# Down projection of a hybrid decoder layer: weight, residual and gain loads moved from GpSimd's DMA queue to SyncE's, and four final norms one step earlier

## The chip, the cores and the metric

One Trainium2 chip, one of its cores. A time is the device time of one execution in microseconds (us). The engines are TensorE (PE, with its weight loads as PEld), VectorE (DVE), ScalarE (ACT), GpSimd (POOL) and SyncE (SP), which only issues DMAs. POOL can issue DMAs too, by a software queue of its own (q0 in the profile); SP's go through the hardware queue (q1).

## The reference, cut to what matters

One decoder layer on 1024 tokens of width 1024, in float32: adaLN conditioning, sliding-window attention and gated linear attention side by side, an output projection, then the MLP and a last RMSNorm:

```python
h = rms_norm(x) * (1.0 + scale2) + shift2
x = x + gate2 * (jnp.square(jax.nn.relu(h @ w_mlp_in[l])) @ w_mlp_out[l])
return rms_norm(x) * final_norm_g
```

`w_mlp_in` is 1024 x 4096 and `w_mlp_out` is 4096 x 1024. The change touches only the second product, hidden (1024 x 4096) times `w_mlp_out`, and what follows it.

## The kernel before, in words

The whole layer is written by hand, engine by engine, with semaphores between the engines. Before the stage in question come the conditioning, the input projection, both attention groups, the output projection and the up projection of the MLP; the down projection begins at 802.4 us.

Both MLP products are computed by a Strassen-like scheme (seven products of sums of quarters in place of eight). The up projection therefore leaves seven forms of the hidden activations, which are written to DRAM (`hidden_forms`, line 483). Float32 accuracy comes from splitting each operand into a high part (`fp32r`, rounded by ScalarE) and a low part (the rest, by VectorE), with three matmuls hi·hi, hi·lo, lo·hi for each product.

The down projection has seven products (`DN_P1, DN_P2, DN_P6, DN_P5, DN_P7, DN_P4, DN_P3`, in this order) of four steps each: 28 steps, numbered n = 0 to 27, where n = 4 x (place of the product) + q. So step 16 is the first of `DN_P7`, step 20 the first of `DN_P4`, step 24 the first of `DN_P3`. For step n:

- SP loads the hidden form, 1 MB in two DMAs (`dn_h_load(n)`, line 510), into `hid_raw[n % 2]`, once VectorE has split off the low part of hidden form n-2.
- ScalarE makes `hid_hi` and `dn_hi` (`down_hi(n)`, lines 2000 and 2012) once PE has ended step n-2.
- VectorE makes `hid_lo` and `dn_lo` (`down_lo(n)`, lines 1569 and 1572). Each adds one to `s_dlo`, which stands at 2n+2 when step n is ready.
- PE then runs 48 matmuls (line 1044). It waits only for `s_dlo` and for the accumulator banks.

The weights of the down projection live in four places. `dn_c` (1 MB for each q) is loaded by SP during the last part of the up projection. `dn_a` and `dn_b` (together 2 MB for each q, `dn_ab_load`) are loaded once, and `down_sums(q)` turns the three in place into the sums that products P6, P5 and P7 need. `dn_ring` is a ring of two buffers of 1 MB (`dn_ring_load(r)`, r = 0 to 11), used by P2, P4 and P3: load r overwrites a buffer whose last reader is named in the code:

```python
step = (NQ * DN_P2, NQ * DN_P4, NQ * DN_P3)[(r - 2) // NQ] + (r - 2) % NQ
pool.wait_ge(s_dlo, 2 * step + 2)
```

so ring load 6 waits until step 20 is ready, load 7 until step 21 is, and so on to load 11 and step 25. The residual `x1` (4 MB in eight DMAs) lies where `dn_a` was, and is loaded back from DRAM once `dn_a` has been read for the last time (`dn_lo` of step 15).

All of `dn_a`, `dn_b`, `dn_ring`, `x1` and the gain of the last norm are loaded by POOL, which does nothing else in this stage. SP carries the hidden forms and the output.

The end: the last product's four banks are added to `x1` (`last_add`), one row tile of 128 tokens each, with a norm for each tile: a sum of squares on ScalarE (line 2060), a variance, a root, three Newton operations and a scaling by VectorE (line 1640). Row tiles 4 to 7 are complete one product earlier, and their norms are done on the way, at n = 26 in the code of both engines. Whatever an engine is given stands in one row: an instruction that waits holds up all that follows it on its engine.

Of the kernel before, what the change touches and what calls it, by code (L numbers as in the profile page):

```python
# [151 lines left out]
def build(nc, x, c, w_ada, b_ada, w_in, w_gate_up, b_gate, gla_norm_g, attn_sinks, rel_bias,  # L152
# [180 lines left out]
    s_dn_ab, s_dn_c = s_ada_w, s_ada_first[0:NQ]  # L333
# [8 lines left out]
    s_x1_back = (s_ada_b, s_wg)  # L342
# [11 lines left out]
    AB_FIRST = 16 * 4 * KT // 4  # L354
    BACK_FIRST = (32, 16)
# [19 lines left out]
    with block:  # L375

        @block.sync
        def _(sp):
# [135 lines left out]
            def dn_c_load(q):  # L514
                for k in range(2):
                    sp.dma_start(dn_c[:, q, 2 * k:2 * k + 2, :],
                                 w_down_d[0, q][:, 2 * k:2 * k + 2, 0:HALF]).then_inc(s_dn_c[q], 16)

            for u in range(NU):
# [6 lines left out]
                if u == NU - 1:  # L526
                    dn_h_load(0)
                    sp.wait_ge(s_prod, 14 * u + 2 * UP_P5 + 2)
                    dn_c_load(0)
                    dn_c_load(1)  # L530
                    dn_h_load(1)
                hid_store_ready(HID_22, u)
                if u == NU - 1:
                    sp.wait_ge(s_prod, 14 * u + 2 * UP_P7 + 2)
                    dn_c_load(2)
                    dn_c_load(3)
# [3 lines left out]
            for n in range(2, NS):  # L540
                dn_h_load(n)
            for t in (4, 5, 6, 7, 0, 1, 2, 3):
# [6 lines left out]
        def _(pool):  # L549
# [37 lines left out]

            def dn_load(dst, block_of, q, landed):
                j, l = block_of
                for k in range(2):  # L590
                    pool.dma_start(dst[:, 2 * k:2 * k + 2, :],
                                   w_down_d[j, q][:, 2 * k:2 * k + 2, l * HALF:(l + 1) * HALF]).then_inc(landed, 16)

            def dn_ring_load(r):

                q = r % NQ
                if r >= 2:
                    step = (NQ * DN_P2, NQ * DN_P4, NQ * DN_P3)[(r - 2) // NQ] + (r - 2) % NQ
                    pool.wait_ge(s_dlo, 2 * step + 2)
                dn_load(dn_ring[r % 2], ((1, 0), (1, 0), (1, 1))[r // NQ], q, s_dn_ring[r % 2])  # L600

            def dn_ab_load(q):
                dn_load(dn_a[:, q], (0, 1), q, s_dn_ab[q])
                dn_load(dn_b[:, q], (1, 1), q, s_dn_ab[q])

            def residual_again(*tiles):
                for t in tiles:
                    pool.dma_start(x1[:, t, :], x1_rows[:, t, :]).then_inc(s_x1_back[t // 4], 16)
# [15 lines left out]
            pool.dma_start(gain[:, :], final_norm_g.rearrange("(a d) -> a d", a=1).broadcast_to([P, D]))\  # L624
                .then_inc(s_gfin, 16)
            for r in range(6, 3 * NQ):
                dn_ring_load(r)
# [462 lines left out]
        def _(v):  # L1090
# [517 lines left out]
            def down_sums(q):  # L1608

                x, y, z = dn_a[:, q, :, :], dn_b[:, q, :, :], dn_c[:, q, :, :]  # L1610
                v.wait_ge(s_dn_ab[q], AB_FIRST + 64)
# [40 lines left out]
            for n in range(1, NS):  # L1652
# [11 lines left out]
                if n == 17:  # L1664
                    v.wait_ge(s_x1_back[0], BACK_FIRST[0] + 64)
# [9 lines left out]
                if n == 21:  # L1675
                    v.wait_ge(s_x1_back[1], BACK_FIRST[1] + 64)
# [5 lines left out]
                if n == 26:  # L1682
# [422 lines left out]
```

## Time and profile before

| | us |
|---|---|
| median of 3 runs (1124.06 to 1130.21) | 1129.14 |
| time of the profiled execution | 1129.14 |
| its span in the trace | 1127.3 |
| PE busy, share of the span | 1043.6 (93%) |
| DVE busy | 703.1 (62%) |
| ACT busy | 462.9 (41%) |
| POOL busy | 94.3 (8%) |
| DMA data moved | 163.17 MB, of it 42.51 MB by POOL's queue |

The span runs from the first to the last instruction of the trace, and the rest of the time, 1.84 us, lies around it. PE is the busy engine; its share of the chain that ended last is 49% by the page's own accounting, nearly all in the two MLP products (lines 1025 and 1044). The down projection takes the stretch from 802.4 to 1113.9 us, and the end of the kernel the 13 us after it.

### The profile page before, as it was taken

What the parts mean: (1) busy time and instruction counts of PE and PEld (TensorE: products, weight loads), DVE (VectorE), ACT (ScalarE), POOL (GpSimd) and SP (SyncE); (2) the same over time, 40 slices, a digit from 0 to 9 for tenths busy, and PEclk for the clock granted to TensorE, in tenths of its full rate; (3) what the DMA queues carried; (4) which work ended last, traced back from release to release, by engine and by line L of the source; (5) the groups of instructions that cost most, each with busy time, mean ns of one, the idle gap of its engine ahead of it and who ended that gap; (6) DMA issues with size and microseconds to landing.
All of it is one profiled execution on the core that took longest, in us unless ns stands there. A gap on an engine that the chain in (4) does not pass through costs nothing.

```text
span 1127.3 us, 12722 instructions
## 1 busy us (share of the span) xinstructions
PE 1043.6 (93%) x4963; PEld 834.7 (74%) x4963; DVE 703.1 (62%) x895; ACT 462.9 (41%) x717; POOL 94.3 (8%) x119
## 2 busy tenths in 40 slices
PE   1699999989999999866999999999989999999995
PEld 1578884866666788755888888888878888888884
DVE  6766753688778443695556465554537944377667
ACT  1641001257767301663454545544433324324242
POOL 0002210022322200000000000000132000001100
PEclk9999998999999999997999999999989999999998
DMA  9928731010001522306434453325897332454623
GB/s 355 290 62 301 248 137 38 0 38 1 1 1 39 167 58 75 149 1 205 168 131 144 164 176 131 126 100 213 307 375 269 142 112 98 164 205 149 219 80 149
DMA packets 87618, 163.17 MB, mean 145 GB/s; under 512 B 15267, under 2 KB 36236, under 8 KB 87564
## 3 DMA queue, kind: packets, MB, share of 16 engines
q1 hardware_dynamic: 75740, 119.90, 30.7%
q0 software_dynamic: 11824, 42.51, 10.5%
q8 instruction: 39, 0.64, 0.2%
q14 instruction: 15, 0.12, 0.0%
HBM read 124.63 MB, written 37.76 MB: 144 GB/s over the span
## 4 chain that ended last, share of the span: by engine, by line
PE 49%; DVE 4%; ACT 2%; issue 1%; DMA 1%; SPq 0%; ACTq 0%; DVEq 0%
PE bank L1025 25%; PE bank L1044 23%; DVE x L1640 1%; DMA hid_raw<-hidden_forms 1%; DVE dn_lo L1572 0%; ACT fin_junk L2060 0%; ACT hid_hi L2000 0%; DVE x L1649 0%; DVE out L1647 0%; DVE h_lo L1482 0%; DVE h_T L1486 0%; DVE hid_lo L1569 0%; DVE h L1486 0%; DVE h_lo_T L1482 0%; ACT h_hi_T L1943 0%
## 5 line engine op out<-in xcount | busy, mean ns | idle before, releaser
L1044 PE MATMUL bank<-dn_hi,hid_hi 128*128 128x512 f32 x448 | 175.7, 392 | 3.5 <-DVE dn_lo L1572 3.5
L1044 PE MATMUL bank<-dn_lo,hid_hi 128*128 128x512 f32 x448 | 175.5, 392 | 0.0
L1044 PE MATMUL bank<-dn_hi,hid_lo 128*128 128x512 f32 x448 | 175.3, 391 | 0.0
L1569 DVE TENSOR_TENSOR hid_lo<-hid_raw,hid_hi 128x2048 fp32r<-128x2048 f32 x28 | 64.1, 2289 | 116.6 <-ACT hid_hi L2000 116.6
L2000 ACT ACTIVATE hid_hi<-hid_raw 128x2048 fp32r<-128x2048 f32 x28 | 53.6, 1915 | 171.0 <-PE bank L1044 155.3
L1025 PE MATMUL bank<-h_hi_T,up_hi 128*128 128x512 f32 x256 | 101.5, 396 | 18.5 <-issue 9.6
L780 PE MATMUL bank<-w_hi,act_hi 128*128 128x512 f32 x256 | 102.4, 400 | 0.9 <-DVE w_lo L1109 0.9
L1025 PE MATMUL bank<-h_lo_T,up_hi 128*128 128x512 f32 x256 | 101.1, 395 | 0.0
L1044 PEld LDWEIGHTS bank<-dn_hi,hid_hi 128*128 128x128 f32 x448 | 84.8, 189 | 21.8 <-DVE dn_lo L1572 3.9
L1025 PE MATMUL bank<-h_hi_T,up_lo 128*128 128x512 f32 x256 | 100.8, 394 | 0.0
L1442 DVE TENSOR_TENSOR up_lo<-up_raw,up_hi 128x1024 fp32r<-128x1024 f32 x48 | 58.7, 1223 | 66.7 <-ACT up_hi L1905 66.7
L780 PE MATMUL bank<-w_hi,act_lo 128*128 128x512 f32 x256 | 99.9, 390 | 0.0
L780 PE MATMUL bank<-w_lo,act_hi 128*128 128x512 f32 x256 | 99.8, 390 | 0.0
L1044 PEld LDWEIGHTS bank<-dn_hi,hid_lo 128*128 128x128 f32 x448 | 84.8, 189 | 17.7
L1044 PEld LDWEIGHTS bank<-dn_lo,hid_hi 128*128 128x128 f32 x448 | 84.8, 189 | 17.6
L1905 ACT ACTIVATE up_hi<-up_raw 128x1024 fp32r<-128x1024 f32 x48 | 50.6, 1057 | 92.5 <-PE bank L1025 64.3
L1714 ACT ACTIVATE w_hi<-raw 128x2048 fp32r<-128x2048 f32 x13 | 24.9, 1915 | 141.7 <-PE bank L650 92.5
L1025 PE MATMUL bank<-h_hi,up_hi 128*128 128x512 f32 x192 | 75.0, 391 | 1.9 <-DVE h_lo L1482 1.9
L1025 PE MATMUL bank<-h_hi,up_lo 128*128 128x512 f32 x192 | 74.7, 389 | 0.0
L1025 PE MATMUL bank<-h_lo,up_hi 128*128 128x512 f32 x192 | 74.7, 389 | 0.0
L1025 PEld LDWEIGHTS bank<-h_hi_T,up_hi 128*128 128x128 f32 x256 | 49.0, 191 | 30.2 <-issue 20.0
L650 PE MATMUL bank<-act_hi,w_hi 128*128 128x512 f32 x160 | 63.4, 396 | 0.4 <-issue 0.4
(225 smaller groups left out, 1890.8 us busy)
## 6 DMA issues: line engine op xcount, KB each, us to landing
hidden_forms<-hid SPq DMA_DIRECT2D x56, 512.0 KB, 3.3
hid_raw<-hidden_forms SPq DMA_DIRECT2D x56, 512.0 KB, 4.5
ada_w<-in_w_ada POOLq DMA_DIRECT2D x32, 512.0 KB, 6.8
up_raw<-in_w_mlp_in SPq DMA_DIRECT2D x32, 512.0 KB, 6.3
dn_ring<-in_w_mlp_out POOLq DMA_DIRECT2D x24, 512.0 KB, 4.9
raw<-in_w_in SPq DMA_DIRECT2D x36, 256.0 KB, 4.8
ada_w_first<-in_w_ada SPq DMA_DIRECT2D x8, 1024.0 KB, 10.5
dn_t<-in_w_mlp_out POOLq DMA_DIRECT2D x16, 512.0 KB, 6.7
```

What stands on the lines that cost most here:

```text
L650: mm = pe.matmul(bank[2 * half + m][:, :], w, act(b)[:, k, half * HALF:half * HALF + HALF], start=(n == 0), stop=(n == 3 * KT - 1))
L780: mm = pe.matmul(b, tok_act(i, 4 * part + k, t), wsl(j, s % 2)[:, k * HALF:(k + 1) * HALF], start=(part == 0 and n == 0), stop=(part == 1 ...
L1025: mm = pe.matmul(b, (up_hi, up_lo)[x][f % 4][:, k, m * P:(m + 1) * P], (h_hi, h_lo)[y][name][:, k, :], start=(UP_STARTS[i] and n == 0), st ...
L1044: mm = pe.matmul(b, (hid_hi, hid_lo)[x][n % 2][:, k, t * P:(t + 1) * P], (dn_hi, dn_lo)[y][n % 2][:, k, :], start=(first and i == 0), stop ...
L1442: v.tensor_tensor(up_lo[f % 4][:, :, :], up_form(f), up_hi[f % 4][:, :, :], ALU.subtract).then_inc(s_wlo, 1)
L1569: v.tensor_tensor(hid_lo[n % 2][:, :, :], hid_raw[n % 2][:, :, :], hid_hi[n % 2][:, :, :], ALU.subtract)\
L1640: v.scalar_tensor_tensor(x1[:, t, :], x1[:, t, :], rstd[:, i:i + 1], gain[:, :], ALU.mult, ALU.mult)\
L1714: a.activation(w_hi[:, par, :], raw[:, par, :], ACT.Copy).then_inc(s_hi, 1)
L1905: a.activation(up_hi[f % 4][:, :, :], up_form(f), ACT.Copy).then_inc(s_whi, 1)
L2000: a.activation(hid_hi[n % 2][:, :, :], hid_raw[n % 2][:, :, :], ACT.Copy).then_inc(s_dhi, 1)
```

## The change

All DMAs that POOL issued in the down projection are now issued by SP, in one row with the loads of the hidden forms. Ring loads 0 and 1 stand behind the first hidden load of the new row (step 2) and no longer at the end of the up projection; `dn_a` and `dn_b` come in four portions between the hidden loads 2 to 6; the residual comes back as a whole, with the gain behind it, between hidden loads 15 and 16; ring loads 4 to 11 stand one behind each hidden load 18 to 25. Their waits are those of before. The norms of row tiles 4 to 7 stand at n = 25 and no longer at n = 26 in the code of VectorE and ScalarE. Semaphores for the landings are renamed and counted anew.

```diff
@@ sync @@
+            def dn_ring_load(r):
+
+                q = r % NQ
+                if r >= 2:
+                    step = (NQ * DN_P2, NQ * DN_P4, NQ * DN_P3)[(r - 2) // NQ] + (r - 2) % NQ
+                    sp.wait_ge(s_dlo, 2 * step + 2)
+                dn_load(dn_ring[r % 2], ((1, 0), (1, 0), (1, 1))[r // NQ], q, s_dn_ring[r % 2])
...
-            for n in range(2, NS):
+
+            sp.wait_ge(s_prod, 14 * NU)
+            dn_h_load(2)
+            dn_ring_load(0)
+            dn_ring_load(1)
+            for form in range(NP):
+                sp.wait_ge(s_hid_out[form], 16 * NU)
+
+            def dn_ab_load(q):
+                dn_load(dn_a[:, q], (0, 1), q, s_dn_a[q])
+                dn_load(dn_b[:, q], (1, 1), q, s_dn_b[q])
+
+            dn_ab_load(0)
+            dn_h_load(3)
+            dn_ab_load(1)
+            for n in range(4, NS):
                 dn_h_load(n)
+                if n in (4, 6):
+                    dn_ab_load(n // 2)
+                if 6 <= n < 8:
+                    dn_ring_load(n - 4)
+                if n == NQ * DN_P5 + 3:
+                    sp.wait_ge(s_dlo, 2 * (NQ * DN_P5 + 4))
+                    for t in range(NT):
+                        sp.dma_start(x1[:, t, :], x1_rows[:, t, :]).then_inc(s_x1[t // 4], 16)
+                    sp.dma_start(gain[:, :], final_norm_g.rearrange("(a d) -> a d", a=1).broadcast_to([P, D]))\
+                        .then_inc(s_gfin, 16)
+                if NQ * DN_P4 - 2 <= n < NS - 2:
+                    dn_ring_load(4 + n - (NQ * DN_P4 - 2))
...
@@ gpsimd @@
-            pool.wait_ge(s_prod, 14 * NU)
-            dn_ring_load(0)
-            dn_ring_load(1)
-            for form in range(NP):
-                pool.wait_ge(s_hid_out[form], 16 * NU)
-            for q in range(NQ):
-                pool.wait_ge(s_dlo, 2 * q + 4)
-                dn_ab_load(q)
-            for r in range(2, 6):
-                dn_ring_load(r)
-            pool.wait_ge(s_dlo, 2 * (NQ * DN_P5 + 4))
-            residual_again(0, 1, 2, 3)
-            pool.wait_ge(s_dlo, 2 * (NQ * DN_P7 + 2))
-            residual_again(4, 5, 6, 7)
...
-            for r in range(6, 3 * NQ):
-                dn_ring_load(r)
...
@@ vector, and in the same way scalar @@
-                if n == 26:
+                if n == 25:
```

SP around the residual, before (hidden loads 15, 16 and 17; `hid_raw` is the buffer, `down_lo` the semaphore `s_dlo`):

```order
L510 DMA hid_raw1_105<-hidden_forms 128x2x512 [waits down_lo,hidden_form_out2]
L510 DMA hid_raw1_105<-hidden_forms 128x2x512
L510 DMA hid_raw0_104<-hidden_forms 128x2x512 [waits down_lo,hidden_form_out4]
L510 DMA hid_raw0_104<-hidden_forms 128x2x512
L510 DMA hid_raw1_105<-hidden_forms 128x2x512 [waits down_lo,hidden_form_out4]
L510 DMA hid_raw1_105<-hidden_forms 128x2x512
```

The same place in the changed kernel (L507 is the hidden load, L570 the residual, L571 the gain):

```order
L507 DMA hid_raw1_105<-hidden_forms 128x2x512 [waits down_lo,hidden_form_out2]
L507 DMA hid_raw1_105<-hidden_forms 128x2x512
L570 DMA x1_125<-x1_rows 128x1024 [waits down_lo]
L570 DMA x1_125<-x1_rows 128x1024 x7
L571 DMA gain_124<-in_final_norm_g 128x1024
L507 DMA hid_raw0_104<-hidden_forms 128x2x512 [waits down_lo,hidden_form_out4]
L507 DMA hid_raw0_104<-hidden_forms 128x2x512
```

Nine DMAs, and a wait for the end of `dn_lo` of step 15, now stand ahead of hidden load 16.

POOL's row before, with ring loads 6, 7 and 8 behind the gain:

```order
L624 DMA gain_124<-in_final_norm_g 128x1024
L591 DMA dn_ring0_117<-in_w_mlp_out 128x2x512 [waits down_lo]
L591 DMA dn_ring0_117<-in_w_mlp_out 128x2x512
L591 DMA dn_ring1_118<-in_w_mlp_out 128x2x512 [waits down_lo]
L591 DMA dn_ring1_118<-in_w_mlp_out 128x2x512
```

SP's row in the changed kernel from hidden load 20 on, with ring loads 6 and 7 (L514):

```order
L507 DMA hid_raw0_104<-hidden_forms 128x2x512 [waits down_lo,hidden_form_out5]
L507 DMA hid_raw0_104<-hidden_forms 128x2x512
L514 DMA dn_ring0_117<-in_w_mlp_out 128x2x512 [waits down_lo]
L514 DMA dn_ring0_117<-in_w_mlp_out 128x2x512
L507 DMA hid_raw1_105<-hidden_forms 128x2x512 [waits down_lo,hidden_form_out5]
L507 DMA hid_raw1_105<-hidden_forms 128x2x512
L514 DMA dn_ring1_118<-in_w_mlp_out 128x2x512 [waits down_lo]
L514 DMA dn_ring1_118<-in_w_mlp_out 128x2x512
```

The ring load that waits for step 20 now stands ahead of hidden load 21, the one that waits for step 21 ahead of hidden load 22, and so on to step 25 and hidden load 26.

ScalarE near the end, before (L2000 and L2012 are `down_hi`, L2060 the squares of row tiles 4 to 7):

```order
L2000 ACTIVATE hid_hi0_106<-hid_raw0_104 128x2048 [waits down_step,down_hidden_landed0]
L2012 ACTIVATE dn_hi0_110<-dn_ring0_117 128x2048 [waits down_ring_landed0]
L2000 ACTIVATE hid_hi1_107<-hid_raw1_105 128x2048 [waits down_step,down_hidden_landed1]
L2012 ACTIVATE dn_hi1_111<-dn_ring1_118 128x2048 [waits down_ring_landed1]
L2060 ACTIVATE fin_junk_123,small_156<-x1_125 128x1024 [waits down_x1] x4
```

VectorE at the same place in the changed kernel (L1561 and L1564 are `down_lo(26)`, L1633 the first scaling):

```order
L1561 TENSOR_TENSOR hid_lo0_108<-hid_raw0_104,hid_hi0_106 128x2048 [waits down_hi]
L1564 TENSOR_TENSOR dn_lo0_112<-dn_ring0_117,dn_hi0_110 128x2048 [waits down_hi]
L1627 TENSOR_SCALAR small_156<-small_156 128x1 [waits squares,final_gain_landed]
L1627 TENSOR_SCALAR small_156<-small_156 128x1 [waits squares] x3
L1111 TENSOR_TENSOR small_156<-small_156 128x1 [waits root]
L1112 TENSOR_TENSOR small_156<-small_156 128x1 [waits vector_own]
L1113 TENSOR_SCALAR small_156<-small_156 128x1 [waits vector_own]
L1114 TENSOR_TENSOR small_156<-small_156 128x1 [waits vector_own]
L1633 SCALAR_TENSOR_TENSOR x1_125<-x1_125,small_156,gain_124 128x1024 [waits rms]
```

On both engines the split of step 27 now stands behind the four norms, which before stood behind it.

## Rows read from the trace of the kernel before

**Rows 1.** Windows: busy us of each engine, PE clock, DMA share, GB/s.

```profile
800.00:900.00 100.00, 96.49 (x413) 79.29 (x412) 68.49 (x35) 36.38 (x24) 20.30 (x28) 0.97 0.79 287
```

**Rows 2.** Waits of PE from 740 us on: total, times, longest.

```profile
PE bank L1044 <- DVE dn_lo L1572: 3.5, 1, 3.5
```

**Rows 3.** The chain that ended last: start, duration, what.

```profile
812.55 0.36 SPq L483
...
813.01 0.51 SPq L510
...
813.57 7.70 DMA hid_raw<-hidden_forms
821.29 1.93 ACT hid_hi L2000
...
827.86 264.33 PE bank L1044 x1152
```

**Rows 4.** Windows of 1 us around two waits of PE; the clock follows POOL.

```profile
824.00:825.00 1.00, 0.34 (x2) 0.00 (x0) 1.00 (x1) 1.00 (x2) 0.00 (x0) 1.00 1.03 389
...
827.00:828.00 1.00, 0.14 (x1) 0.14 (x1) 1.00 (x2) 1.00 (x1) 0.00 (x0) 0.61 1.01 377
...
834.00:835.00 1.00, 1.00 (x6) 0.82 (x5) 0.00 (x0) 0.00 (x0) 0.69 (x1) 0.97 1.04 383
...
486.00:487.00 1.00, 0.00 (x0) 0.00 (x0) 1.00 (x2) 0.61 (x1) 0.00 (x0) 1.00 0.00 0
```

**Rows 5.** Tile hid_raw, 778 to 784.9 us: issue ns, first and last issue; landing.

```profile
L510 SPq DMA_DIRECT2D hid_raw<-hidden_forms x4: 467/673/969, 779.0 to 783.8; - x4
...
DMA to landing us min/median/max: 5.0/7.5/9.8
```

**Rows 6.** Tile x_in: eight loads of 512 KB in a row on SP.

```profile
L420 SPq DMA_DIRECT2D x_in<-in_x x8: 630/1233/1315, 14.4 to 22.6; - x8
...
DMA to landing us min/median/max: 15.1/15.8/16.0
```

**Rows 7.** Tile hid_raw, 950 to 956.5 us: one pair with nothing beside it.

```profile
L510 SPq DMA_DIRECT2D hid_raw<-hidden_forms x2: 360/416/472, 955.1 to 955.5; - x2
...
DMA to landing us min/median/max: 3.6/4.0/4.5
```

**Rows 8.** The page, DMA issues: size, median us to landing.

```profile
hidden_forms<-hid SPq DMA_DIRECT2D x56, 512.0 KB, 3.3
```

**Rows 9.** Timeline of POOL: start, us, what, idle before and its releaser.

```profile
968.47 2.14 POOL L608 DMA_DIRECT2D x<-x_rows  x4 [84.92 <-DVE dn_lo L1572]
...
1023.25 1.45 POOL L591 DMA_DIRECT2D dn_ring<-in_w_mlp_out  x2 [30.44 <-DVE dn_lo L1572]
```

**Rows 10.** Timeline of ACT: hi parts of steps 4, 16, 17 and 27, squares.

```profile
842.03 1.92 ACT L2000 ACTIVATE hid_hi<-hid_raw 128x2048 fp32r<-128x2048 f32 x1 [13.43 <-PE bank L1044]
...
972.59 1.92 ACT L2000 ACTIVATE hid_hi<-hid_raw 128x2048 fp32r<-128x2048 f32 x1 [7.16 <-PE bank L1044]
...
983.47 1.92 ACT L2000 ACTIVATE hid_hi<-hid_raw 128x2048 fp32r<-128x2048 f32 x1 [7.16 <-PE bank L1044]
...
1092.27 1.92 ACT L2000 ACTIVATE hid_hi<-hid_raw 128x2048 fp32r<-128x2048 f32 x1 [7.16 <-PE bank L1044]
...
1095.89 1.04 ACT L2060 ACTIVATE fin_junk<-x 128x1024 f32<-128x1024 f32 x1
```

**Rows 11.** Timeline of DVE: lo parts of steps 15, 20, 27; norms and additions.

```profile
965.87 2.28 DVE L1572 TENSOR_TENSOR dn_lo<-dn_t,dn_hi 128x2048 fp32r<-128x2048 f32 x1
...
1020.52 2.28 DVE L1572 TENSOR_TENSOR dn_lo<-dn_ring,dn_hi 128x2048 fp32r<-128x2048 f32 x1
...
1096.42 2.28 DVE L1572 TENSOR_TENSOR dn_lo<-dn_ring,dn_hi 128x2048 fp32r<-128x2048 f32 x1
...
1107.18 1.28 DVE L1640 SCALAR_TENSOR_TENSOR x<-x,small,gain 128x1024 f32<-128x1024 f32 x1
...
1109.71 0.69 DVE L1647 TENSOR_TENSOR out<-bank,gate 128x512 f32<-128x512 f32 x1
```

More of the change, by code:

```diff
@@ L512, in dn_h_load, with dn_load @@
                         .then_inc(s_dn_h[n % 2], 16)
-            def dn_c_load(q):
+            def dn_load(dst, block_of, q, landed):
+                j, l = block_of
                 for k in range(2):
-                    sp.dma_start(dn_c[:, q, 2 * k:2 * k + 2, :],
-                                 w_down_d[0, q][:, 2 * k:2 * k + 2, 0:HALF]).then_inc(s_dn_c[q], 16)
+                    sp.dma_start(dst[:, 2 * k:2 * k + 2, :],
+                                 w_down_d[j, q][:, 2 * k:2 * k + 2, l * HALF:(l + 1) * HALF]).then_inc(landed, 16)
+            def dn_ring_load(r):
[4 more added lines that the diff above has]
+                dn_load(dn_ring[r % 2], ((1, 0), (1, 0), (1, 1))[r // NQ], q, s_dn_ring[r % 2])
             for u in range(NU):
@@ L528, in _ @@
                     sp.wait_ge(s_prod, 14 * u + 2 * UP_P5 + 2)
-                    dn_c_load(0)
-                    dn_c_load(1)
+                    for q in range(2):
+                        dn_load(dn_c[:, q], (0, 0), q, s_dn_c[q])
                     dn_h_load(1)
@@ L534, in _ @@
                     sp.wait_ge(s_prod, 14 * u + 2 * UP_P7 + 2)
-                    dn_c_load(2)
-                    dn_c_load(3)
+                    for q in range(2, NQ):
+                        dn_load(dn_c[:, q], (0, 0), q, s_dn_c[q])
                 hid_store_ready(HID_12, u)
             hid_sums_store(NU - 1)
-            for n in range(2, NS):
-                dn_h_load(n)
+            sp.wait_ge(s_prod, 14 * NU)
[11 more added lines that the diff above has]
+            for n in range(4, NS):
+                dn_h_load(n)
+                if n in (4, 6):
[10 more added lines that the diff above has]
+                    dn_ring_load(4 + n - (NQ * DN_P4 - 2))
             for t in (4, 5, 6, 7, 0, 1, 2, 3):
@@ L586, in _ @@
                 pool.tensor_tensor(silu_g[:, :], g_copy[:, :], silu_g[:, :], ALU.mult).then_inc(s_sg, 1)
[L588 to L608, printed above, removed]
-            pool.wait_ge(s_prod, 14 * NU)
-            dn_ring_load(0)
-            dn_ring_load(1)
-            for form in range(NP):
-                pool.wait_ge(s_hid_out[form], 16 * NU)
-            for q in range(NQ):
-                pool.wait_ge(s_dlo, 2 * q + 4)
-                dn_ab_load(q)
-            for r in range(2, 6):
-                dn_ring_load(r)
-            pool.wait_ge(s_dlo, 2 * (NQ * DN_P5 + 4))
-            residual_again(0, 1, 2, 3)
-            pool.wait_ge(s_dlo, 2 * (NQ * DN_P7 + 2))
-            residual_again(4, 5, 6, 7)
-            pool.dma_start(gain[:, :], final_norm_g.rearrange("(a d) -> a d", a=1).broadcast_to([P, D]))\
-                .then_inc(s_gfin, 16)
-            for r in range(6, 3 * NQ):
-                dn_ring_load(r)
         @block.tensor
@@ L1610, in down_sums @@
                 x, y, z = dn_a[:, q, :, :], dn_b[:, q, :, :], dn_c[:, q, :, :]
-                v.wait_ge(s_dn_ab[q], AB_FIRST + 64)
+                v.wait_ge(s_dn_a[q], FIRST + 32)
+                v.wait_ge(s_dn_b[q], FIRST + 32)
                 v.tensor_tensor(y, y, x, ALU.subtract).then_inc(s_dsum, 1)
@@ L2075, in _ @@
                     down_hi(n + 1)
-                if n == 26:
+                if n == 25:
                     for i in range(4):
```

9 lines of the change are left out of this document (3 added, 6 removed).

## The prediction, made before the changed kernel was run

> **What bounds the kernel now.** I read the windows by stage first: between 800 and 900 us PE is busy for 96.5 of 100 us at a mean clock of 0.97, so one stretch there holds all that can be won inside the stage [rows 1]. The waits of PE name it: one wait of 3.5 us, for `dn_lo` [rows 2]. The chain of waits says where: the last store of hidden sums is issued at 812.55, hidden load 2 at 813.01, its data lands at 821.27 (813.57 + 7.70), the split of step 2 takes until 827.86, and from there PE runs 24 steps without a gap until 1092.19 [rows 3]. From landing to the first matmul are 6.6 us. Step 1 had ended at 824.3. The 1-us windows show the price of that wait: PE goes on at the lower of its two clock levels (0.5, 1.2 GHz) and is back at 2.4 GHz near 834 [rows 4]. A step at full clock takes 983.47 - 972.59 = 10.88 us [rows 10]; step 2 took 842.0 - 827.86 = 14.1, so the clock cost 3.3. A wait of about 1 us at 486 left the clock at 1.00 [rows 4].
>
> After 1092 us the timelines of ScalarE and VectorE end the kernel: the norms of row tiles 4 to 7 begin at 1095.89 and hold VectorE until 1108.46, then it adds and scales the last four tiles to the end [rows 10, 11].
>
> **How fast one row of DMAs lands.** All that follows rests on this. In a burst of eight DMAs of 512 KB on SP, the first was issued at 779.0 and landed after 5.0 us (784.0), the last at 783.8 after 9.8 (793.6): 9.6 us for seven distances, 1.37 each, in the order of issue [rows 5]. Eight loads of rows of x, issued from 14.4 to 22.6, landed after 15.1 to 16.0: from 29.5 to 38.6, 1.30 each [rows 6]. An idle queue lands its first DMA after 3.6 us and the second 4.9 after the first was issued [rows 7]. I take 1.33 us for each further DMA of 512 KB.
>
> The Trainium skill (page "DMA: Bandwidth & Descriptors", section "Bandwidth") puts the HBM limit of one core at about 358 GB/s; by that a DMA of 512 KB would take 1.46 us, and the forecast would be some 5 us later (an estimate from that figure: 0.13 more for each of 38 landings on the path). Rows 5 and 6 show 383 and 403 GB/s, so the trace is faster than that limit.
>
> **Head of the stage (steps 2 and 3).** POOL's ring loads 0 and 1 no longer run while the last stores are written, so a store lands 3.3 us after its issue [rows 8], the last one at 815.9. Hidden load 2 is two DMAs behind it: 815.9 + 2.7 = 818.5, or 817.9 if the queue were idle [rows 7]. With 818.2, PE starts step 2 at 824.8, 0.5 us after step 1, and the clock should stay. That gains 3.0 of the wait and 3.3 of clock. What is late next is hidden load 3: ahead of it stand ring loads 0 and 1 and the first portion of `dn_a`/`dn_b`, eight DMAs, which with its own two makes 10 x 1.33 = 13.3 us, landing at 831.5. Step 3 can start at 838.1, while step 2 ends at 824.8 + 10.9 = 835.7: a wait of 2.4. Step 3 started at 842.0 before [rows 10]. Net gain 3.9 us. Bounds: 6.3 if load 3 is in time, 0.6 if the clock falls in the wait of 2.4. Hidden load 4 lands six DMAs later, at 839.5, and is needed 6.6 before step 3 ends at 849.0: in time.
>
> **The residual (step 16).** `dn_lo` of step 15 ends at 968.15 [rows 11]; POOL started the residual there, beside the hidden loads, which were already under way [rows 9]. Now hidden load 16 stands behind this wait, eight residual DMAs and the gain. Its second DMA is the eleventh: 968.2 + 3.6 + 10 x 1.3 = 984.8; ready 6.6 later, at 991.4. PE ends step 15 at 983.4 [rows 10]. Wait 7.9 us, and I add the 3.3 of clock that 3.5 us of waiting cost at 827: **+11.2**. Bounds: 0, if the hidden load passes the residual; 7.9 + 0.7 + 3.3 = 12 with 1.37 a DMA.
>
> **The ring (steps 22 to 26).** Before, hidden load n+1 was issued a whole step ahead and the ring load beside it. Now ring load 6 waits until step 20 is ready and hidden load 21 is issued behind it, so the two halves form a loop: step n ready, four DMAs land (3.6 + 3 x 1.33 = 7.6), split of step n+1 (6.6 to the matmul, as in rows 3), step n+1 ready. One turn takes 14.15 us, against 10.88 for a step of PE. Step 20 is ready at 1022.8 [rows 11], and six turns later, at 1022.8 + 84.9 = 1107.7, step 26, which PE could have started at 1092.2 [rows 10]. The first turn still fits its slack, the second costs 2.5, each further one 3.3: 15.5 us in all. PE's clock doesn't enter here: at the lower level a step takes 10.9 + 3.3 = 14.1, which fits in a turn. Bounds: 0 if hidden loads don't queue behind ring loads (a turn of 4.9 + 6.6 = 11.5 stays in the slack); 18 with turns of 14.6.
>
> **The end (norms one step earlier).** Left alone this edit would win: VectorE started its second last addition at 1109.71 although that bank was full at 1103.1 + 5.4 = 1108.5, so 1.3 us. But step 26 is late. ScalarE starts the squares 2.8 us before the step's split ends (1095.89 against 1098.70); from there to the end of the four scalings are 12.6 us (to 1108.46) [rows 10, 11]. With step 26: 1104.9 + 12.6 = 1117.5, and only then comes the split of step 27 on VectorE, two operations of 2.28: 1122.1. PE ends step 26 at 1118.6 and waits 3.5 more. The second bank of step 27 is full at 1127.5; VectorE took it up at 1109.8 before; what follows, 17.5 us to the end of the span, is the same. So from the ring on **+17.7**, of which 15.5 is the ring. If the clock falls in this last wait, the banks come up to 3.3 later; I put 2.0.
>
> **Costed at nothing.** The renamed semaphores; SP's issues (0.36 to 0.5 us each [rows 5, 7], below the 1.33 that a landing takes); POOL's empty row, which nothing waits for. Ring loads 2 to 5 wait for steps 4 to 7, and each has more than a step until its data is read, in SP's row too.
>
> **Sum.** Span 1127.3 - 3.9 + 11.2 + 17.7 + 2.0 = 1154.3. The profiled execution had 1.84 us around its span and was itself the median, 1129.14. Forecast **1156 us**, 2.4% slower.
>
> **Rivals.**
>
> *Nothing queues behind anything* (faster). If a hidden load's data passes older DMAs of its queue, the three waits don't form. Then the head gains 6.3, the end 1.3: 1121.5 us. The Trainium skill ("DMA: Bandwidth & Descriptors", section "Queues, rings and completion order") says that data descriptors carry no barrier, so a later DMA's data may be written before an earlier one's. Rows 5 and 6 speak against passing at this size: eight landings in order at equal distance, the last one 9.8 us after its issue where an idle queue gives 3.6 to 4.5. Chance 0.07. It decides as soon as a hidden load issued behind four DMAs lands within 5 us.
>
> *Only the residual hurts*: the ring's turn stays under 10.9 plus its slack, since the ring load's four halves overlap more than in a saturated queue. -3.9 + 11.2 - 1.3: 1135 us. For it: the pair alone lands in 4.9. Against it: four DMAs at the rate of rows 6 take 5.2 us, and the 2.3 that an idle queue adds ahead of them (3.6 - 1.3) makes the turn 14.1 again. Chance 0.1.
>
> *The change does nothing*, because SP's row runs far enough ahead: 1129. Against it the waits in the row itself: the residual and each ring load wait for a step that is only just ready. Chance 0.03.
>
> *More waits than I count*: the clock falls at step 3 too and at every late step, and turns take 14.6: +3.3 + 2.7 + 1.3, 1163 us. For it: PE's wait before the fall at 827 was 3.5, and those of the ring are 3.3. Chance 0.15.
>
> *Forecast as worked out*: 0.65.
>
> **How the numbers follow.** The forecast's own range is 1149 to 1161 (head 0.6 to 6.3, end with and without the clock, 14.0 to 14.4 a turn). The range that holds 8 in 10 reaches towards both neighbours: 1140 to 1164. A change under 0.5% (5.6 us) is what a measurement of this kernel can't tell from none. Faster by more: 0.07, the first rival. Within: 0.05, the third rival and what lies beside it. Slower: 0.88.
>
> **What would show it.** In the profile after: waits of PE at line 1044's matmuls for `dn_lo`, one near 2 us at step 3, one of 7 to 9 us near 980, four or five of 3 us from about 1055 on; windows around the large wait with the clock at 0.5; the issue of hidden load 16 behind the residual, landing 13 us or more after its issue; POOL without any DMA in this stage. The 3.5 us wait at 824 must be gone. The forecast is wrong if PE has no wait at step 16, or if `dn_lo` of steps 22 to 26 come closer together than 13 us.

## The result, and the profile after

The changed kernel took 1162.9 us (median of 4 runs, 1160.86 to 1168.81) against 1129.09 us of the kernel before on the same chip (4 runs, 1124.06 to 1130.21). The ratio is 1.032 [1.029, 1.035]: 3.2% slower, where 2.4% were forecast. The profiled execution had a span of 1164.5 us, against 1127.3 before and 1154.3 forecast, so 10.2 us have to be explained beside the 27.0 that were foreseen. With the 1.8 us that lie around a span, this execution took about 1166.3 us, some 3.4 more than the median of its kernel; the sums below are of this one execution.

The page shows the move of the loads first (queue, kind: packets, MB, share of 16 engines). In the matmuls of the down projection it shows where PE stood idle (busy us and mean ns, then idle before and its releaser).

```profile
span 1164.5 us, 12725 instructions
PE 1054.9 (91%) x4963; PEld 840.4 (72%) x4963; DVE 703.4 (60%) x895; ACT 463.1 (40%) x717; POOL 60.7 (5%) x70
...
q0 software_dynamic: 4768, 16.82, 4.2%
...
L1036 PE MATMUL bank<-dn_hi,hid_hi 128*128 128x512 f32 x448 | 180.0, 402 | 29.6 <-DVE dn_lo L1564 29.6
```

GpSimd's own queue is down from 42.51 MB to 16.82. The bytes are the same (163.18 MB for 163.17), and so is the work of the engines. But PE now waits 29.6 us for `dn_lo`, where it waited 3.5 [rows 2]. The waits of PE from 740 us on (in total, times, longest) are nine in place of one:

```profile
PE bank L1036 <- DVE dn_lo L1564: 29.6, 9, 9.5
```

The windows of the kernel after spread them over the stage (columns as in [rows 1]); the last four are three windows of 1 us behind the waits before steps 2, 3 and 16, and one of 15 us over one turn of the ring.

```profile
800.00:900.00 100.00, 94.95 (x410) 77.81 (x410) 66.12 (x34) 35.97 (x24) 0.00 (x0) 0.98 0.76 271
900.00:1000.00 100.00, 90.48 (x390) 74.43 (x389) 44.56 (x23) 34.58 (x22) 0.00 (x0) 0.95 0.39 141
1000.00:1100.00 100.00, 90.44 (x380) 73.37 (x379) 56.05 (x28) 28.45 (x18) 0.00 (x0) 0.94 0.34 119
...
829.00:830.00 1.00, 1.00 (x6) 0.83 (x5) 0.00 (x0) 0.00 (x0) 0.00 (x0) 1.00 1.06 391
...
844.00:845.00 1.00, 1.00 (x4) 0.81 (x3) 0.00 (x0) 0.88 (x1) 0.00 (x0) 0.50 1.06 389
996.00:997.00 1.00, 1.00 (x4) 0.81 (x3) 1.00 (x1) 0.20 (x1) 0.00 (x0) 0.50 1.06 412
...
1068.00:1083.00 15.00, 13.54 (x49) 10.71 (x50) 11.22 (x6) 3.72 (x2) 0.00 (x0) 0.84 0.39 140
```

The stretch from 800 to 900 us, which lost 3.5 us of PE before [rows 1], now loses 5.05, and the two after it 9.5 each. The DMA engines are no busier in the last two than before (share 0.39 and 0.34; before it was 0.40 and 0.42, and windows with a full queue show 1.06): they had room. The experiments below show that it is the order of the loads that costs. The timeline of SP shows that order. Columns are start, duration of the whole group, line and transfer; a group of loads that spans steps is long because of the waits inside it (`dn_t` is here `dn_a` and `dn_b`).

```profile
810.88 3.96 SPq L480 DMA_DIRECT2D hidden_forms<-hid  x4
814.96 1.75 SPq L507 DMA_DIRECT2D hid_raw<-hidden_forms  x2
816.76 2.54 SPq L514 DMA_DIRECT2D dn_ring<-in_w_mlp_out  x4
819.87 2.73 SPq L514 DMA_DIRECT2D dn_t<-in_w_mlp_out  x4
822.70 2.90 SPq L507 DMA_DIRECT2D hid_raw<-hidden_forms  x2
...
970.67 4.61 SPq L570 DMA_DIRECT2D x<-x_rows  x8
975.32 0.58 SPq L571 DMA_DIRECT2D gain<-in_final_norm_g  x1
976.00 18.07 SPq L507 DMA_DIRECT2D hid_raw<-hidden_forms  x6
...
1037.77 0.89 SPq L514 DMA_DIRECT2D dn_ring<-in_w_mlp_out  x2
1038.75 0.93 SPq L507 DMA_DIRECT2D hid_raw<-hidden_forms  x2
1052.57 0.89 SPq L514 DMA_DIRECT2D dn_ring<-in_w_mlp_out  x2
```

From 1037.77 on every ring load starts within 0.1 us of a step becoming ready, and the hidden load of the next step starts 1 us later. The loop of the prediction is there. The chain of waits runs through it (start, duration, what):

```profile
824.44 11.54 DMA hid_raw<-hidden_forms
...
842.50 121.62 PE bank L1036 x528
...
976.65 12.21 DMA hid_raw<-hidden_forms
...
995.38 24.70 PE bank L1036 x96
...
1039.21 6.86 DMA hid_raw<-hidden_forms
1046.09 1.93 ACT hid_hi L1993
1048.04 2.29 DVE hid_lo L1561
1050.34 2.21 DVE dn_lo L1564
1054.01 7.55 DMA hid_raw<-hidden_forms
...
1124.16 4.16 ACT fin_junk L2053 x8
...
1138.84 2.21 DVE dn_lo L1564
1141.09 5.77 PE bank L1036 x24
```

Before, this chain was PE without a gap from 827.86 on [rows 3]. Now it goes load, split, load, split from 1039 us until step 26. The split of step 27 ends at 1141.05, behind the norms, whose squares now end at 1128.32.

The ring loads have kept their waits. The other loads haven't, though the section on the change says that all did: `dn_a` and `dn_b` stood behind waits for steps 1 to 4 on GpSimd and have none of their own now, and the second half of the residual waited for step 17 and now goes with the first, behind step 15. So part of the change is when loads start, and not only the row that they stand in.

Readiness of steps (end of `dn_lo`), read off VectorE's timelines, is the yardstick for what follows. In the turns of the ring, where each step is late, PE's clock has no part in it:

| step | 1 | 2 | 3 | 15 | 16 | 20 | 21 | 22 | 23 | 24 | 25 | 26 | 27 |
|---|---|---|---|---|---|---|---|---|---|---|---|---|---|
| before | 807.8 | 827.8 | 832.2 | 968.1 | 979.0 | 1022.8 | 1033.8 | 1044.3 | 1055.4 | 1066.1 | 1077.0 | 1087.8 | 1098.7 |
| after | 809.7 | 828.1 | 842.4 | 970.6 | 995.3 | 1037.7 | 1052.5 | 1068.0 | 1082.7 | 1097.8 | 1112.6 | 1126.9 | 1141.0 |

### The profile page after: what moved, and what is told of

The parts are those of the page before. It is cut to its first block, busy times and chain, and to the rows that moved or that the text cites. A ratio compares the mean times of both kernels' runs of the same rounds, so it can differ in the third digit from the quotient of the medians.

```text
span 1164.5 us, 12725 instructions
## 1 busy us (share of the span) xinstructions
PE 1054.9 (91%) x4963; PEld 840.4 (72%) x4963; DVE 703.4 (60%) x895; ACT 463.1 (40%) x717; POOL 60.7 (5%) x70
## 2 busy tenths in 40 slices
DMA packets 92739, 163.18 MB, mean 140 GB/s; under 512 B 15267, under 2 KB 36236, under 8 KB 92684
## 3 DMA queue, kind: packets, MB, share of 16 engines
q0 software_dynamic: 4768, 16.82, 4.2%
## 4 chain that ended last, share of the span: by engine, by line
PE 38%; DVE 8%; DMA 6%; ACT 3%; SPq 2%; issue 2%; ACTq 0%; DVEq 0%
PE bank L1017 25%; PE bank L1036 13%; DMA hid_raw<-hidden_forms 6%; DVE dn_lo L1564 2%; DVE hid_lo L1561 2%; ACT hid_hi L1993 2%; DVE x L1633 1%; SPq L514 1%; SPq L507 1%; SPq L570 0%; ACT fin_junk L2053 0%; DVE h_lo L1474 0%; DVE h_T L1478 0%; DVE x L1623 0%; DVE out_u L1621 0%
## 5 line engine op out<-in xcount | busy, mean ns | idle before, releaser
L1036 PE MATMUL bank<-dn_hi,hid_hi 128*128 128x512 f32 x448 | 180.0, 402 | 29.6 <-DVE dn_lo L1564 29.6
L1036 PE MATMUL bank<-dn_lo,hid_hi 128*128 128x512 f32 x448 | 178.5, 398 | 0.0
L1036 PE MATMUL bank<-dn_hi,hid_lo 128*128 128x512 f32 x448 | 178.3, 398 | 0.0
L1561 DVE TENSOR_TENSOR hid_lo<-hid_raw,hid_hi 128x2048 fp32r<-128x2048 f32 x28 | 64.1, 2291 | 147.2 <-ACT hid_hi L1993 147.2
```

The costliest lines, as they stand in the source:

```text
L1036: mm = pe.matmul(b, (hid_hi, hid_lo)[x][n % 2][:, k, t * P:(t + 1) * P], (dn_hi, dn_lo)[y][n % 2][:, k, :], start=(first and i == 0), stop ...
L1561: v.tensor_tensor(hid_lo[n % 2][:, :, :], hid_raw[n % 2][:, :, :], hid_hi[n % 2][:, :, :], ALU.subtract)\
```

## The experiments

Theory A is the prediction's mechanism: what stands ahead of a hidden load in SP's row, waits included, holds it back, at three places (head, residual, ring), and each costs what it costs alone. The rivals were that it is the queue that matters and not the order (SP's queue slower than two queues side by side), that another edit of the change costs the rest, and, for the excess over the forecast, that one landing costs more than 1.33 us. Times are medians, with the interval of the ratio to the kernel before (1128.47, 1128.56, 1128.27 and 1127.43 us in the four batches).

### The ring loads back on GpSimd (a_ring_pool)

Ring loads 6 to 11 go to GpSimd again, with their waits; the rest is as changed.

```diff
-                if NQ * DN_P4 - 2 <= n < NS - 2:
+                if NQ * DN_P4 - 2 <= n < NQ * DN_P4:
                     dn_ring_load(4 + n - (NQ * DN_P4 - 2))
...
+            for r in range(6, 3 * NQ):          # on pool, each with its old wait
```

> Changed kernel, but ring loads 6 to 11 go back to GpSimd's queue with the waits they have. Theory (loop through SP's row): in the trace of the changed kernel step 26 is ready at 1126.9 and could have started at 1107.2 without the late hidden loads, and the second bank of step 27 fills at 1146.9 in place of 1123.5, so the time falls by about 23 us, to 1140 us, and the steps 21 to 26 are ready 10.9 us apart. Rival (the bytes, not the row: ring and hidden loads share the same bandwidth whichever queue issues them): steps stay some 14 to 15 us apart and the time stays within 3 us of 1163.

Measured: 1139.13 us, ratio 1.011 [1.009, 1.014]. PE's waits fell from nine to three:

```profile
PE bank L1045 <- DVE dn_lo L1573: 12.1, 3, 9.3
```

Steps 20 to 26 became ready 10.5 to 11.1 us apart, the pace of PE. The turn of the ring is thereby the largest part of the loss, 23.8 us of 33.8 by the medians.

### The residual back on GpSimd (a_resid_pool)

```diff
-                if n == NQ * DN_P5 + 3:
-                    sp.wait_ge(s_dlo, 2 * (NQ * DN_P5 + 4))
-                    for t in range(NT):
-                        sp.dma_start(x1[:, t, :], ...)
+            pool.wait_ge(s_dlo, 2 * (NQ * DN_P5 + 4))
+            for t in range(NT):
+                pool.dma_start(x1[:, t, :], ...)
```

> Changed kernel, but the eight residual loads and the gain go back to GpSimd's queue, all of them at the end of the low split of step 15. Theory (hidden load 16 stands behind nine DMAs in one queue): the wait of PE before step 16, 9.5 us, and the 3 us of lower clock behind it go, so 1150 to 1151 us. Rival (4.5 MB at once would delay the hidden load from any queue): a wait of several us stays before step 16, and the time falls by less than 5 us, to 1158 or more.

Measured: 1151.36 us, ratio 1.022 [1.020, 1.025], 11.5 less than the changed kernel. The waits of PE, and POOL's timeline between 800 and 1000 us:

```profile
PE bank L1036 <- DVE dn_lo L1564: 19.3, 9, 4.0
...
966.85 4.26 POOL L617 DMA_DIRECT2D x<-x_rows  x8 [591.77 <-DVE dn_lo L1564]
```

All eight residual loads leave at once here, behind step 15 as in the changed kernel, but beside the hidden load and not ahead of it. PE has no wait at step 16, and none longer than 4.0 anywhere, so it isn't the earlier start of the second half that costs. The ring's turns stayed at 14.4 to 15.2 us. Taken off one at a time the two places give 23.8 + 11.5 = 35.3 us, against 33.8 for the whole change: they are its loss, and the medians show nothing that the head adds. The 1.5 us too many are within their scatter. No run takes both off and leaves the head as it is.

### The order in SP's row alone (a_hidden_first)

The two experiments above changed queue and order together. This one keeps every load on SP and puts ring loads 6 to 11 behind the hidden load of the next step.

```diff
-                if NQ * DN_P4 - 2 <= n < NS - 2:
-                    dn_ring_load(4 + n - (NQ * DN_P4 - 2))
+                if n in (18, 19):
+                    dn_ring_load(n - 14)
+                if 21 <= n < 27:
+                    dn_ring_load(n - 15)
```

> Changed kernel, but each of ring loads 6 to 11 stands behind the next hidden load in SP's row, not ahead of it; all else as changed. Theory (a loop by order in the row): same as giving them back to GpSimd, 1139 to 1141 us, steps 21 to 26 ready 10.9 us apart. Rival (one queue can't carry both in a step): steps 13 us or more apart, 1150 us or more.

Measured: 1138.74 us, ratio 1.009 [1.006, 1.012], the same as with the ring on GpSimd (1139.13). Steps 20 to 26 became ready 10.5 to 11.1 us apart. Waits of PE, and the last long piece of its chain:

```profile
PE bank L1038 <- DVE dn_lo L1566: 13.9, 3, 9.1
...
993.44 128.25 PE bank L1038 x552
```

From step 16 on PE runs without a gap, with all loads in one queue. That settles the rival for the ring: one queue is wide enough, and the order in it was the cost. For the residual the same is shown by `sp_reordered` below, in one go with other edits.

### How much one DMA in the turn costs (a_ring_one, a_ring_four)

`a_ring_one` loads only the first half of ring loads 6 to 11; half of the weights of six steps are then not loaded, so it computes with old ones. `a_ring_four` adds two DMAs of the same size to each, into a buffer that nothing reads any more.

```diff
+                halves = 2 if r < 6 else 1          # a_ring_one
...
+                    if n >= NQ * DN_P4:             # a_ring_four
+                        dn_load(dn_b[:, 2], (1, 0), 0, s_spare)
```

> Changed kernel with only the first half of each of ring loads 6 to 11 (one DMA in place of two), so half of the weights of six steps is not loaded. Theory: a turn shrinks by one landing, 14.9 to 13.5 us, 8 us in six turns, 1155 us. Rival (there is a fixed cost of about 2 us whenever a hidden load follows a weight load, so the number of DMAs hardly matters): a turn stays above 14.3, 1159 us or more.

> Changed kernel with two more DMAs of 512 KB (weights into unused space) behind each ring load 6 to 11 and ahead of the next hidden load; nothing reads them. Theory (each DMA ahead costs one landing at the queue's rate, 1.3 to 1.4 us): a turn grows from 14.9 to 17.6 us, in all six turns 16 us, 1179 us. Rival (the queue is not limited by landings here but by fixed latency of each group): less than 1 us a turn, below 1169 us.

Measured: 1155.34 us, ratio 1.026 [1.021, 1.030], and 1182.01 us, ratio 1.050 [1.046, 1.053]. Readiness of steps 20 to 26 gives the turn: 1031.0 to 1113.2 in the one, 13.70 each; 1034.7 to 1141.3 in the other, 17.77; with two DMAs it was 1037.7 to 1126.9, 14.86. So the second DMA costs 1.15 us a turn and the third and fourth 1.45 each, by one profile of each kernel. The times say the same: 7.6 us less and 19.1 more than the changed kernel's. The turn grows with each DMA that stands ahead of the hidden load, as theory A says, and the price of one is near 1.33 on the mean, and higher for the third and fourth than for the second.

### Hidden load 3 first (a_h3_first)

Hidden load 3 goes right behind hidden load 2, and the weight portions of the first steps one load later.

```diff
             dn_h_load(2)
+            dn_h_load(3)
             dn_ring_load(0)
...
-                if n in (4, 6):
-                    dn_ab_load(n // 2)
+                if n in (4, 5, 6):
+                    dn_ab_load(n - 3)
```

> Changed kernel, but hidden load 3 is issued right behind hidden load 2, and each later portion of the two weight quarters one place later. Theory (load 3 is late because eight DMAs stand ahead of it): the wait of 3.4 us before step 3 and the 1.9 us of lower clock behind it go, 5.3 us in all, 1157.6 us. Rival (the head is bound by the rate of landings, so the wait only moves to step 4 or 5): within 2 us of 1163.

Measured: 1159.98 us, ratio 1.029 [1.027, 1.031], 2.9 less than the changed kernel, though the intervals overlap; that lies between the 5.3 that I expected and the 2 of the rival. Waits of PE, and a window of 1 us after its first:

```profile
PE bank L1035 <- DVE dn_lo L1563: 26.9, 8, 9.3
...
824.00:825.00 1.00, 1.00 (x4) 0.80 (x3) 1.00 (x2) 0.06 (x1) 0.00 (x0) 0.50 1.04 383
```

The wait at step 3 is gone: that step is ready at 826.8, while PE is still in step 2. A fall of the clock is still there, behind the wait of 2.1 before step 2. The edit needn't be its cause. Seven executions here have the head of the changed kernel as it is. In four (`after`, `a_norm26`, `a_hidden_first`, `a_ring_four`) PE waited 1.7 to 1.9 us before step 2 and kept its clock, then 3.0 to 3.6 before step 3 and lost 1.7 to the lower level. In three (`a_ring_pool`, `a_resid_pool`, `a_ring_one`) it waited 2.0 to 2.5, lost the 1.7 in step 2, and waited only 0.7 to 0.9 before step 3. From readiness of step 1 to the end the profile is 4.4 us shorter than the changed kernel's; the wait at step 3 and the clock behind it had cost 4.8 there.

### The norms by themselves (a_norm26, b_norm25)

In `a_norm26` the changed kernel has its norms of tiles 4 to 7 at step 26 again, in `b_norm25` the kernel before has them at step 25, with nothing else changed.

```diff
-                if n == 25:
+                if n == 26:          # at both places, a_norm26
...
-                if n == 26:
+                if n == 25:          # at both places, b_norm25
```

> Changed kernel, but the four norms of row tiles 4 to 7 stand at n = 26 again. Theory (behind a late step 26 the norms delay the split of step 27): 1.3 us faster where step 26 ran at the lower clock, up to 3.5 us where it did not: 1159.5 to 1161.6 us. Rival (the early norms are a win by themselves, VectorE is free sooner): 1.3 us slower, 1164.2 us.

> Kernel before, but the four norms of row tiles 4 to 7 stand at n = 25: this part of the change alone. Theory (with step 26 in time the norms fit ahead of the split of step 27, and VectorE takes the banks as they fill): 1.3 us less, 1127.2 us for 1128.5, step 27 still ready before PE ends step 26 (about 1 us ahead). Rival (even here the norms make step 27 late): a wait of PE before step 27 and no gain or a loss.

Measured: 1164.07 us, ratio 1.032 [1.030, 1.035], and 1128.01 us, ratio 1.000 [0.998, 1.001]. With the norms at 26 PE has eight waits in place of nine (28.5 us), the last is gone: from readiness of step 1 to the end the profile is 1.4 us shorter than after, while the times say 1.2 longer, within the scatter of both. So the times give no sign for the changed kernel. Where step 26 is in time, the 1.3 us that I expected from this edit don't show in this time either (1128.01 against 1128.56).

The traces do show them. From the end of PE's last matmul to the end of the span it is 13.4 us in the kernel before (1113.93 to 1127.3), and 13.3 and 13.4 in the two kernels below that also keep the norms at 26 and step 26 in time. In `b_norm25` it is 12.2 (1115.12 to 1127.3), as in every other kernel with the norms at 25. So this edit shortens the end by 1.2 us where step 26 is in time. In the changed kernel the end takes 12.2 us with the norms at either place, and with them at 25 PE waits another 1.4 us before step 27. `b_late_norm25` below differs from `b_ring_late` by this edit alone, and its median is 1.1 us lower.

### What the wait before step 2 comes from (b_ring_late, b_late_norm25, sp_reordered)

The kernel before had one wait of 3.5 us [rows 2], which the prediction put down to GpSimd's ring loads 0 and 1 running beside the last stores. `b_ring_late` lets those loads wait for hidden load 2; `b_late_norm25` adds the norms at 25; `sp_reordered` has all loads in SP's row, but in an order by need: hidden load 3 behind 2, the residual in two parts behind hidden loads 16 and 17, the ring loads behind the next hidden load, and the norms at 25.

```diff
-            pool.wait_ge(s_prod, 14 * NU)          # b_ring_late, b_late_norm25
+            pool.wait_ge(s_dn_h[0], 64)
...
+                if n in (16, 17):                  # sp_reordered
+                    for t in range(4 * (n - 16), 4 * (n - 16) + 4):
```

> Kernel before, but GpSimd issues ring loads 0 and 1 only once hidden load 2 has landed. Theory (these four DMAs delay the last stores and hidden load 2): step 2 is ready about 1.9 us after PE ends step 1, as in the changed kernel, in place of 3.5, and the clock stays at its higher level, so 1.6 + 3.3 = 4.9 us less: 1123.6 us. Hidden load 3 is in time since only hidden load 2 stands ahead of it in SP's queue. Rival (the wait of 3.5 us is the chain of stores itself): less than 1.5 us gained.

> Kernel before with both edits: ring loads 0 and 1 after hidden load 2, and the norms at n = 25. Theory: the gains add, 4.9 + 1.3 = 6.2 us, 1122.3 us for 1128.5, faster than both kernels. Rival (either gain is taken back by the other wait): 1127 us or more.

> Changed kernel with every load still in SP's row, in another order: hidden load 3 right behind hidden load 2, weight portions one place later, four residual loads behind hidden load 16 and four with the gain behind hidden load 17, and each ring load 6 to 11 behind the next hidden load. Theory (only the order in the row costs, the hardware queue does not): all waits but the first (1.9 us) go, and the norms at n = 25 gain 1.3, so 1122 to 1124 us. Rival (one queue is too few for this traffic: landings in order are the cost): waits of several us stay in the ring steps and the time is above 1135 us.

Measured: 1126.46 us, ratio 0.998 [0.997, 0.999]; 1125.37, 0.997 [0.996, 0.998]; 1125.01, 0.997 [0.995, 0.998]. Waits of PE in `b_ring_late`:

```profile
PE bank L1044 <- DVE dn_lo L1572: 2.0, 1, 2.0
```

And in `sp_reordered`, with a 1-us window after it:

```profile
PE bank L1039 <- DVE dn_lo L1567: 2.1, 1, 2.1
...
828.00:829.00 1.00, 1.00 (x4) 0.78 (x3) 1.00 (x2) 0.41 (x1) 0.00 (x0) 0.50 1.05 387
```

All three gain 2 to 4 us, and all three keep a wait of 2.0 to 2.1. The wait came out near the 1.9 that I expected of `b_ring_late`, and the clock stayed at 1.00 behind it, but the time fell by 2.1 us and not by 4.9. The traffic of POOL's ring loads was thus worth 1.5 us of the wait: with nothing of POOL beside them the last four stores and hidden load 2 still land too late. What the three share is the place of hidden load 2, behind stores that VectorE has to finish first. `sp_reordered` shows besides that moving every load to SP can be had at no loss at all: neither the residual nor the ring leaves a wait of PE.

### Hidden load 2 ahead of the last stores (b_h2_early, sp_early)

What was still open was whether bandwidth or the place in SP's row makes the last wait. `b_h2_early` is the kernel before with one line moved; POOL's loads stay as they were and still run beside the stores. `sp_early` is `sp_reordered` with hidden loads 2 and 3 there.

```diff
                 hid_store_ready(HID_12, u)
+            dn_h_load(2)
             hid_sums_store(NU - 1)
...
-            for n in range(2, NS):
+            for n in range(3, NS):
```

> Kernel before with one line moved: hidden load 2 ahead of the four last stores; GpSimd's loads as before. Theory: the wait of 3.5 us before step 2 goes with the 1.5 to 3.1 us of lower clock behind it, 5 to 6.6 us less: 1122 to 1123.5 us for 1128.5. Rival (GpSimd's ring loads, which share the bandwidth, are the cause): at least 2 us of wait stay and the time is 1126 us or more.

> The reordered kernel (all loads in SP's row), with hidden loads 2 and 3 ahead of the four last stores of hidden sums. Both read a form that was stored long before, so only their place in the row holds them. Theory (the wait before step 2 comes from standing behind stores that wait for VectorE's sums until 812.5 us): no wait of PE from step 0 to step 27, and 2.1 us of wait and 1.7 of lower clock go: 1121.2 us against 1125.0. Rival (earlier loads delay the stores and the later loads, or the wait moves to step 4): 1124 us or more.

Measured: **1120.25 us**, ratio 0.995 [0.993, 0.997], and **1119.86 us**, ratio 0.994 [0.992, 0.996]. The timeline of SP in `b_h2_early`, its chain, and one of its windows:

```profile
797.97 1.38 SPq L510 DMA_DIRECT2D hid_raw<-hidden_forms  x2
806.75 3.96 SPq L483 DMA_DIRECT2D hidden_forms<-hid  x4
...
800.39 282.89 PE bank L1045 x1248
...
800.00:900.00 100.00, 100.00 (x443) 82.85 (x442) 74.12 (x39) 36.06 (x24) 20.32 (x28) 1.00 0.79 290
```

The chain and two windows of `sp_early`:

```profile
801.18 299.21 PE bank L1039 x1320
...
800.00:900.00 100.00, 100.00 (x443) 82.81 (x442) 74.12 (x39) 36.07 (x24) 0.00 (x0) 1.00 0.74 272
...
1000.00:1100.00 100.00, 100.00 (x443) 82.77 (x442) 73.80 (x64) 39.08 (x38) 0.00 (x0) 1.00 0.44 158
```

Issued at 797.97 in place of 813.01 [rows 3], hidden load 2 is no longer on the path, and PE works 100.00 of 100 us at full clock, with the DMA engines as busy as before (share 0.79, 290 GB/s; [rows 1] has 0.79, 287). Its two DMAs took 13.4 and 15.1 us to land here and were still in time. So the place is enough to remove all 3.5 us, with POOL's traffic left as it was, where taking that traffic away removed 1.5. Moving one line is worth 7.2 us, all that the stage had to give (3.5 of wait and 3.1 of clock in the trace of the kernel before). Both kernels beat the one before by 0.5 to 0.6%; which of the two is better isn't resolved.

## Why the prediction was right and where it was wrong

The direction was right, and so were the two places that cost, the residual and the ring. The gain forecast for the head was not there, and the sizes of the other two were too small: 1156 was forecast. The result lies at the number of the case that the prediction called "more waits than I count" (1163, chance 0.15), but that is in part luck: of its three terms the clock at step 3 cost 1.7 and not 3.3, the ring 4.3 and not 2.7, and the 1.3 more for late steps was not spent. In terms of the profiled span:

| term | predicted | measured |
|---|---|---|
| all ahead of the stage | 0 | +1.9 |
| head (steps 2 and 3) | -3.9 | +0.5 |
| residual (step 16) | +11.2 | +12.5 |
| ring and end | +19.7 | +22.3 |
| sum | +27.0 | +37.2 |

**Ahead of the stage, +1.9.** Step 1 was ready at 809.7 against 807.8. The change touches nothing that step 1 waits for, and the profiles of the other kernels whose row is unchanged up to there have it between 803.7 and 810.3. This is scatter between executions, which a sum made on one span carries along.

**The head is the step that failed.** With the 1.9 us taken off, hidden load 2 should have landed at 820.1, PE should have started step 2 half a microsecond late at full clock, and step 3 at 840.0. The issue of hidden load 2, and the landing of its two DMAs:

```profile
L507 SPq DMA_DIRECT2D hid_raw<-hidden_forms x2: 462/853/1244, 815.0 to 815.5; - x2
...
DMA to landing us min/median/max: 5.3/5.7/6.1
```

It landed at 815.5 + 6.1 = 821.6, 1.5 late: the last store of the burst of four took 3.9 us, where the median of all 56 [rows 8] was 3.3, and an idle queue [rows 7] was too good a model for the two loads behind it. The wait before step 2 was 1.9 us, and the clock stayed at 1.00 after it (window 829:830). Hidden load 3 came late as foreseen, and later:

```profile
L507 SPq DMA_DIRECT2D hid_raw<-hidden_forms x2: 1165/1431/1697, 822.7 to 824.4; - x2
...
DMA to landing us min/median/max: 11.5/11.6/11.7
```

That is 836.0, 14.4 behind hidden load 2, where ten landings at 1.33 made 13.3. The wait before step 3 was 3.1, not 2.4, and after it the clock fell (window 844:845, 0.50) and took 1.7. Step 3 started at 842.50, or 840.6 with the 1.9 taken off, where 838.1 was forecast: 2.5 us late, and with the 1.7 of clock 4.2 of the 4.4 in the table. They used up the gain of 3.9. The prediction named that fall as a bound (0.6) and then took the value without it, though its own [rows 4] had a fall after a wait of 3.5. In the three executions whose clock fell in step 2, waits and clock of the head add up to 4.4 to 5.0 us, against 6.8 here and 6.6 before, so the gain was at most 2.2 us and never 3.9. `b_ring_late` and `b_h2_early` show the deeper error of this step: it took the removed company of POOL's loads for the cure, and that was worth 1.5 of the 3.5 us; the place of hidden load 2 was worth all of them.

**The residual held, undersized by 1.3.** The wait was 9.5 us, and the clock took 2.9 (two steps in 24.70 us, window 996:997). Issue and landing of the eight residual loads:

```profile
L570 SPq DMA_DIRECT2D x<-x_rows x8: 332/460/1166, 970.7 to 974.1; - x8
...
DMA to landing us min/median/max: 3.1/7.5/10.1
```

Hidden load 16 landed at 988.9 (976.65 + 12.21), 18.2 us after the first residual DMA was issued at 970.67; I had 3.6 + 10 x 1.3 = 16.6. The first landed after 3.1, so each of the ten behind it took 1.51. The loads of x at the kernel's start [rows 6] were too good a model.

**The ring held, undersized by 4.3.** Turns were 14.8, 15.5, 14.7, 15.0, 14.8 and 14.3 us, 14.86 on the mean against 14.15. Step 26 was 19.8 late, not 15.5. Of the first turn the four DMAs landed 3.7, 4.9, 7.0 and 8.3 us after the first issue, where I had 3.6 and steps of 1.33 to 7.6: the excess is the distance from the ring load to the hidden load (2.1). The two ring experiments bear out the price of a further DMA on the mean (1.15 and 1.45); why that one distance is longer stays open.

**The end held, oversized by 1.7.** Step 27 was ready 14.2 us after step 26 (I had 14.4), so the norms do push its split back. PE waited 1.4 us for it, where I had 3.5, as part of step 26 ran at the lower level. The 2.0 for the clock were not spent: PE ran at 1.00 from 1141 on. The clock did fall in the turns of the ring (0.84 in the window above) and cost nothing, as the prediction had it, since the loads were later still.

**The rivals.** That nothing queues behind anything is refuted: in the down projection, SP's copies of 512 KB landed in the order of issue in all fifteen traces, but for one pair: in `a_ring_one` a hidden load issued at 1044.89 landed after 5.7 us, 0.16 us ahead of the ring load issued before it. The Trainium skill ("DMA: Bandwidth & Descriptors", section "Queues, rings and completion order") says that a later descriptor may finish its write before an earlier one. That pair agrees, so a kernel must not rely on the order for correctness; for an estimate of time it held. By the 358 GB/s that the Trainium skill has ("DMA: Bandwidth & Descriptors", section "Bandwidth") the forecast would have been 1161, an estimate from that figure, and nearer to the result than mine. But the rate was not held to it: the windows after have 389 to 412 GB/s while the queue is full, and in the residual's own stretch, before PE resumes,

```profile
974.00:989.00 15.00, 11.86 (x53) 9.49 (x51) 0.00 (x0) 0.11 (x1) 0.00 (x0) 1.00 1.01 377
```

377 GB/s. The Trainium skill ("HBM Reference", section "Specifications (TRN2)") says that a core which streams alone draws more than its share, and these rows agree. Why landings lie 1.51 apart at a rate by which 512 KB take 1.39 isn't explained by any run.

## What to carry to other kernels

A queue's row is a program: a load that must wait for a late step holds back every load behind it, so put the load that is needed next ahead of the wait. Before one blames bandwidth for a late load, look at what stands ahead of it in its own row and what that waits for; here one moved line was worth 7 us, and two queues in place of one nothing that could be measured. Take the landing time of a load from a row in which as many DMAs stand ahead of it as will stand there after the change, not from the median of its kind.

## What the runs showed of the hardware

- In one queue a further DMA of 512 KB cost 1.15 us for a second one ahead of the waiting load (`a_ring_one`), 1.45 each for a third and fourth (`a_ring_four`), and 1.51 each behind the first residual load (`after`); at the kernel's start it was 1.30 [rows 6].
- SP's issue of a DMA took 0.36 us with nothing under way [rows 7], and 1.2 and 1.7 us with some eight under way (822.70, two in 2.90 us). The prediction costed it at nothing. These two DMAs landed 11.5 to 11.7 us after their issue, so the issue was not what they waited for.
- The same wait of PE is not the same loss of clock. After 3.5 and 3.6 us the low level took 3.1 us in the kernel before and 1.5 in `b_norm25`. After 2.0 to 2.5 us it took 1.6 to 1.7 in six profiles (`b_late_norm25`, `sp_reordered`, `a_h3_first`, `a_ring_pool`, `a_resid_pool`, `a_ring_one`) and didn't come in `b_ring_late`. After 1.7 to 1.9 in the four others it didn't come. An estimate should carry both ends for any wait of about 2 us or more here.
